# A two-model kernel on one core: scale and shift of the first layer in column blocks, the first three weight tiles opened together

## The chip, the core and the metric

The kernel runs on one core of a Trainium2 chip: TensorE (PE) for matmuls, VectorE (DVE), ScalarE (ACT) and GpSimd (POOL) for elementwise work, SyncE (SP) to issue DMAs; ACT issues DMAs too. The metric is the device time of one execution in microseconds (us). Three runs of the kernel before took 3167.6 to 3170.61 us, with a median of 3168.3 us.

## What is computed

The input x has 512 positions of 1024 features (float32). It goes through two layers of a first block and then two layers of a second block. The change touches only the start of the first layer:

```python
def _layer(x, c, positions, norm_g, w_ada, b_ada, w_in, ...):
    mod = jax.nn.silu(c) @ w_ada + b_ada            # 1024 x 3072, one row of c
    shift, scale, gate = jnp.split(mod, 3, axis=-1)
    h = _rmsnorm(x, norm_g) * (1.0 + scale[:, None, :]) + shift[:, None, :]
    proj = h @ w_in
    (rq, rk, rv, rg, xbc, dt_raw, z, fq, fk, fv, fg, f_raw) = jnp.split(proj, IN_OFFSETS, axis=-1)
    ...
    xbc = jax.nn.silu(_causal_dwconv(xbc, conv_w, conv_b))
    ...
    return x + gate[:, None, :] * out
```

So before the first column of `proj` can be made, the kernel needs x and its root mean square, 4 MB of `w_ada` for scale and another 4 MB for shift (of the 12 MB of this layer), and the first weights of `w_in`. The rest of the net (retention, a chunked state-space scan, attention, feed-forward layers, a recurrent scan, dilated attention) is the same in both kernels.

## The kernel before

Activations lie with features on the partitions, as 8 tiles ("k tiles") of 128 features by 512 positions. A `Linear` streams its weights in pieces of 1024 inputs by 128 outputs (512 KB, `raw`, a ring of 4, issued by SP). Each piece is split in two numbers of lower precision: ACT writes `w_hi` (L403), DVE writes the rest `w_lo` (L412), both in rings of 3 (`AHEAD`). PE then makes one output tile of 128 by 512 with three matmuls for each k tile, op_hi by w_hi, op_lo by w_hi and op_hi by w_lo (L503): 24 matmuls a tile, 16 for tile 0, whose piece is half as wide and carries both halves side by side. A tile is summed in one of four banks (`acc`), which its reader on ACT or DVE has to free.

The opening runs as follows. x comes in two loads. ACT squares it (L970), PE sums the squares over the partitions (L1001) with idle matmuls between them (L1014, 128x512), ACT and DVE make the reciprocal root, and DVE copies it (L745, `rstd`). Scale and shift are summed from 8 chunks of 1 MB (`Modulation`, two k rows in each): DVE adds five of them, row by row (L1132, L1135, 128x1024); PE takes three as 32 columns for each row (L1187, the "direct" chunks); PE turns the sums into columns (L230). DVE then scales x (L1227, 8 tiles), ACT adds the shift and rounds to `op_hi` (L1249), DVE makes `op_lo` (L1235). After the 8 `op_lo` the tiles run one after the other. Tile 0 feeds a chain of small steps of the state-space part ("soft": L1367 to L1466), tiles 1 to 12 a causal convolution, for which ACT copies the bank (L1283, L1286), DVE adds three taps (L1301) and ACT applies Silu (L1290).

Beside these tiles a second `Modulation`, `later`, sums the other vectors that both layers need: 32 rows of 512 KB (`late_ada`), two buffers, loads issued by ACT (L1099), rows added by DVE (L1132, L1135), columns made by PE (L230). It starts a fixed 20 units after the planned start of tile 1.

The order of instructions on each engine is settled when the kernel is built. Every stage yields planned times, and `weave` emits on each engine whatever has the lowest one; engines then run in that order and wait for each other by semaphores. The plan is in its own units, not in us. `Linear` gives each k tile 0.7 units, so tiles are 5.6 units apart.

## Time and profile before

| | kernel before |
|---|---|
| median of 3 runs | 3168.3 us (3167.6 to 3170.61) |
| the profiled execution | 3166.86 us, span 3165.0 us |
| PE busy | 3110.7 us (98%) |
| DVE busy | 1710.2 us (54%) |
| ACT busy | 1210.4 us (38%) |
| chain that ended last | PE 86%, DVE 4%, ACT 3%; L503 alone 72% |
| HBM read | 311.41 MB, 101 GB/s over the span |

The profiled execution is 1.4 us below the median and 1.9 us above its own span. The shares are means over the whole net; the opening is the first 43 us or so, and the stage of the convolution reaches to about 110 us.

### The profile page before, as it was taken

The numbers are of one execution on the slowest core, as the hardware profiler recorded it, in microseconds if no ns is written. First come the engines' busy times: TensorE is split into PE (matmuls) and PEld (weight loads), VectorE is DVE, ScalarE is ACT, GpSimd is POOL, SyncE is SP. The second block draws the span as 40 slices with busy tenths as digits, with TensorE's granted clock in tenths as the row PEclk, the third lists the DMA queues.
The fourth block names the chain that finished last, engine by engine and source line by source line (L and its number), as shares of the span: only waits on it lengthen the run. The fifth ranks groups of instructions, "written<-read, shape, count | busy, mean of one in ns | idle before, by whom it ended". The sixth has DMA issues, their size and how long they took to land.

```text
span 3165.0 us, 43857 instructions
## 1 busy us (share of the span) xinstructions
PE 3110.7 (98%) x18128; PEld 2469.4 (78%) x18128; DVE 1710.2 (54%) x2549; ACT 1210.4 (38%) x1925; POOL 477.6 (15%) x407
## 2 busy tenths in 40 slices
PE   9999999999999999999999999999999999999999
PEld 7776778877777888887777788888878887678887
DVE  7875556845556443447877544435474334554433
ACT  4355534535542422233344432223252224542221
POOL 0022112003110311113321021111011001021110
PEclk9999999999999999999999999999999999999999
DMA  6774233447332333343200133333323333033332
GB/s 259 235 191 139 74 100 127 119 118 172 91 107 64 93 98 99 94 119 97 68 2 2 35 123 107 94 100 94 96 84 100 94 91 92 15 97 99 94 100 80
DMA packets 103497, 321.62 MB, mean 102 GB/s; under 512 B 10488, under 2 KB 26116, under 8 KB 101124
## 3 DMA queue, kind: packets, MB, share of 16 engines
q1 hardware_dynamic: 80564, 275.82, 28.4%
q10 hardware_dynamic: 22736, 43.00, 5.2%
q8 instruction: 145, 2.38, 0.3%
q14 instruction: 52, 0.43, 0.0%
HBM read 311.41 MB, written 9.72 MB: 101 GB/s over the span
## 4 chain that ended last, share of the span: by engine, by line
PE 86%; DVE 4%; ACT 3%; issue 1%; POOL 0%; DMA 0%; ACTq 0%; DVEq 0%; POOLq 0%
PE acc L503 72%; PE acc L1616 1%; PE acc L2639 1%; PE acc L2625 1%; PE aux L1927 1%; PE aux L1938 1%; PE acc L1951 1%; PE acc L2126 1%; PE aux L2115 1%; PE aux L3427 1%; ACT w_hi L403 0%; DVE ssd_ex L1513 0%; DVE w_lo L412 0%; PE aux L230 0%; PE aux L3459 0%
## 5 line engine op out<-in xcount | busy, mean ns | idle before, releaser
L503 PE MATMUL acc<-op_hi,w_hi 128*128 128x512 f32 x2624 | 1068.5, 407 | 5.0 <-ACT conv_sums L1286 2.2
L403 ACT ACTIVATE w_hi<-raw 128x1024 fp32r<-128x1024 f32 (+2 forms) x476 | 493.2, 1037 | 1450.3 <-PE acc L503 1436.0
L503 PE MATMUL acc<-op_lo,w_hi 128*128 128x512 f32 x2624 | 1025.1, 391 | 0.0
L503 PE MATMUL acc<-op_hi,w_lo 128*128 128x512 f32 x2608 | 1017.2, 390 | 0.0
L412 DVE TENSOR_TENSOR w_lo<-raw,w_hi 128x1024 fp32r<-128x1024 f32 (+2 forms) x474 | 575.0, 1213 | 240.2 <-ACT w_hi L403 239.8
L503 PEld LDWEIGHTS acc<-op_hi,w_hi 128*128 128x128 f32 x2624 | 493.6, 188 | 146.1 <-issue 46.5
L503 PEld LDWEIGHTS acc<-op_lo,w_hi 128*128 128x128 f32 x2624 | 494.3, 188 | 105.1 <-issue 9.8
L503 PEld LDWEIGHTS acc<-op_hi,w_lo 128*128 128x128 f32 x2608 | 489.9, 188 | 104.7
L503 PE MATMUL acc<-ffn_hi,w_hi 128*128 128x512 f32 x800 | 311.4, 389 | 0.0
L503 PE MATMUL acc<-ffn_hi,w_lo 128*128 128x512 f32 x800 | 311.2, 389 | 0.0
L503 PE MATMUL acc<-ffn_lo,w_hi 128*128 128x512 f32 x800 | 311.2, 389 | 0.0
L877 POOL TENSOR_TENSOR ffn_gate<-ffn_gate,rstd 128x512 f32<-128x512 f32 x66 | 114.8, 1739 | 796.2 <-ACT ffn_gate L868 796.2
L626 DVE SCALAR_TENSOR_TENSOR x<-acc,x 128x512 f32<-128x512 f32 x112 | 77.4, 691 | 271.2 <-PE acc L503 271.2
L857 DVE TENSOR_TENSOR ffn_product<-ffn_gate,acc 128x512 f32<-128x512 f32 x88 | 60.4, 687 | 254.0 <-PE acc L503 244.7
L503 PEld LDWEIGHTS acc<-ffn_hi,w_lo 128*128 128x128 f32 x800 | 150.2, 188 | 31.5
L503 PEld LDWEIGHTS acc<-ffn_lo,w_hi 128*128 128x128 f32 x800 | 150.2, 188 | 31.0
L503 PEld LDWEIGHTS acc<-ffn_hi,w_hi 128*128 128x128 f32 x800 | 150.2, 188 | 31.0
L852 DVE TENSOR_TENSOR ffn_gate<-acc,rstd 128x512 f32<-128x512 f32 x66 | 45.7, 692 | 168.8 <-PE acc L503 168.7
L1563 POOL TENSOR_TENSOR ssd_ex<-ssd_ex,const 128x256 f32<-128x256 f32 x64 | 57.8, 910 | 332.3 <-DMA ssd_ex<-cum 332.3
L1399 ACT ACTIVATE ssd_ex<-ssd_ex,ssd_ncum 128x512 f32<-128x512 f32 (+3 forms) x128 | 67.0, 553 | 40.1 <-POOL ssd_ex L1563 20.9
L877 POOL TENSOR_TENSOR ffn_gate<-ffn_gate,square_sums 128x512 f32<-128x512 f32 x22 | 39.2, 1780 | 239.4 <-ACT ffn_gate L868 239.4
L1513 DVE TENSOR_TENSOR ssd_ex<-ssd_ex,ssd_cb 128x1024 f32<-128x1024 f32 (+1 forms) x64 | 61.9, 982 | 16.6 <-ACT ssd_ex L1399 16.2
(618 smaller groups left out, 3529.8 us busy)
## 6 DMA issues: line engine op xcount, KB each, us to landing
raw<-in_w SPq DMA_DIRECT2D x436, 512.0 KB, 3.7
late_ada<-in_ada ACTq DMA_DIRECT2D x32, 512.0 KB, 4.0
...
ssd_ex<-cum ACTq DMA_DIRECT2D x16, 512.0 KB, 5.5
...
ada<-in_ada ACTq DMA_DIRECT2D x4, 1024.0 KB, 14.4
ada<-in_ada SPq DMA_DIRECT2D x4, 1024.0 KB, 23.0
...
```

The costliest lines, as they stand in the source:

```text
L403: act.activation(self.w_hi[g % AHEAD][:, 0:k, 0:n], self.raw[s][:, 0:k, 0:n], ACT.Copy).then_inc(self.split_hi.handle, 1)
L412: dve.tensor_tensor(lo, self.raw[g % RING][:, 0:k, 0:n], hi[:, 0:k, 0:n].bitcast(F32), ALU.subtract).then_inc(self.split_done.handle, 1)
L503: mm = pe.matmul(self.bank(s, g), w[:, k, :], a[:, k, 0:s.n], start=(k == 0 and q == 0), stop=(k == k_tiles - 1 and q == len(passes) - 1))
L626: dve.scalar_tensor_tensor(out=x[:, u, :], in0=bank, scalar=self.scale(u), in1=x[:, u, :], op0=ALU.mult, op1=ALU.add).then_inc(core.freed[ ...
L852: dve.tensor_tensor(f.gate[:, slot, :], bank, f.rstd, ALU.mult).then_inc(freed, 1)
L857: dve.tensor_tensor(f.product[:, slot, :], f.gate[:, slot, :], bank, ALU.mult).then_inc(freed, 1)
L877: pool.tensor_tensor(f.gate[:, q % 2, :], f.gate[:, q % 2, :], f.rstd, ALU.mult).then_inc(*f.gated.inc())
L1399: act.activation(self.ex[b][:, e, :], self.ex[b][:, e, :], ACT.Exp, scale=-1.0, bias=self.ncum[:, b, 2 * pair + e:2 * pair + e + 1]).then_ ...
L1513: dve.tensor_tensor(ex, ex, tiled(cb[pair // 4][:, at[b]:at[b] + n], 2), ALU.mult).then_inc(*self.weighted.inc())
L1563: pool.tensor_tensor(ex, ex, tiled(self.core.c("r_neg_k"), 2), ALU.subtract).then_inc(*self.masked.inc())
L1616: mm = pe.matmul(core.acc[2 + pair % 2][e * HD:(e + 1) * HD, b * P:T], self.xdt[:, b, h * SSD_DIM:(h + 1) * SSD_DIM], self.ex[b][:, e, :], ...
L1927: pe.matmul(core.aux[e][:, 0:n], self.q[half[e], j, t * P:(t + 1) * P], self.k[half[e], j, 0:n], start=True, stop=True).then_inc(*self.sco ...
```

## The change

- Scale and shift come in 4 blocks of 256 columns (`FirstGains`), each as one DMA of 1 MB for scale and one for shift, which the host lays out so that a block is contiguous on each partition. PE makes all of shift (32 matmuls of one column for each block); of scale DVE adds six of eight rows (128x256) and PE two, then PE adds DVE's sums.
- `FirstNormIn` scales, rounds and splits two k tiles after each block.
- Tiles 0, 1 and 2 open together: for k tiles 0 to 5, PE runs 2, 3 and 3 matmuls for the three tiles, then the last two k tiles tile by tile. Tiles 1 and 2 count 0.18 instead of 0.7 units for a k tile in the plan, so everything from tile 3 on is planned 2 x 8 x 0.52 = 8.3 units earlier; `later` keeps its start.
- x comes in three loads; DVE adds the eight squares (7 additions of 128x512), so PE sums them with 4 matmuls instead of 32. Ten idle matmuls stand at the start and two ahead of the first products.
- Pieces 0, 1 and 2 are loaded among the blocks (piece 0 by SP, 1 and 2 by ACT). The conv tiles of this layer begin with the bank acc[3] and then alternate two others. The Sqrt table is loaded ahead.

```diff
 class Linear(Stage):
+                if opening and 0 < len(self.tiles) < AHEAD:
+                    step = 0.18
...
+        def opened():
+            core, opening, ready = self.core, self.tiles[:AHEAD], self.tiles[0][0].ready
+            for k in range(KD - 2):
+                for i, (s, u, g, k_tiles, *_) in enumerate(opening):
+                    yield self.opening(k, i)
+                    if k == 0:
+                        pe.wait_ge(core.split_done.handle, g + 1)
+                    if i == 0:
+                        pe.wait_ge(*ready(k))
+                    product(s, g, k, k_tiles)
+            for i, (s, u, g, k_tiles, *_) in enumerate(opening):
+                yield self.opening(KD - 2, i)
+                for k in range(KD - 2, KD):
...
 class Startup(Stage):
-            sp.dma_start(core.x[:, 0:KD // 2, :], ...
+            sp.dma_start(core.x[:, 2:4, :], ...
-            sp.wait_ge(*self.part_landed)
-            for g in range(2):
-                core.load_piece(sp, g)
+            self.gains.load(sp, 0, 0)
+            core.load_piece(sp, 0)
+            for part in range(1, self.gains.parts):
+                self.gains.load(sp, part, 0)
...
+            act.dma_start(core.x[:, 4:8, :], ...
+            act.dma_start(core.x[:, 0:2, :], ...
+            self.gains.load(act, 0, 1)
+            core.load_piece(act, 1)
+            core.load_piece(act, 2)
+            for part in range(1, self.gains.parts):
+                self.gains.load(act, part, 1)
...
-            for i, j in enumerate(LANDING):
-                yield 3.1 + 0.1 * i
-                self.idle(pe)
...
+class FirstGains(Stage):
+    PER, SUMMED = 2, 6
+    AT = (12.0, 15.0, 18.0, 21.0)
...
+        def sums():
+            for part in range(self.parts):
+                yield self.AT[part] - 0.9 if part else 1.0
...
+                dve.wait_ge(*self.landed[part][1].ge(16))
+                slot, out = self.slots[part][1], self.sums[part % 2]
+                for k in range(self.SUMMED):
...
+        def scales():
+            for part in range(self.parts):
+                yield self.AT[part] - 0.95 if part else 5.1
+                pe.wait_ge(*self.landed[part][1].ge(16))
+                products(self.slots[part][1], self.scale_bank, part, range(self.SUMMED, KD), False)
+                yield self.AT[part] - 0.94 if part else 6.8
+                pe.wait_ge(*self.stepped.ge((part + 1) * self.SUMMED))
...
+class FirstNormIn(Stage):
+    def time(self, j, lag, step):
+        part, i = divmod(j, FirstGains.PER)
+        return FirstGains.AT[part] + lag + step * i
...
+    def product_time(self, k, tile):
+        return self.time(k, 0.9, 1.2) + 0.1 * tile
...
+                Segment(NXBC, core.op, self.conv, banks=[core.acc[3], *(banks[::-1] * NXBC)[:NXBC - 1]] if self.l == 0 else banks),
...
-    linear = Linear(core, segments, at=25.0)
+    linear = Linear(core, segments, at=25.0, opening=norm0.product_time)
     later.start = linear.starts[1] + 20.0
-    later.free, later.bank_free = [norm0.src.ge(KD)], [linear.freed_of(0)]
+    later.free, later.bank_free = [norm0.src.ge(KD)], [linear.freed_of(0), linear.freed_of(1)]
```

What this does to the order of instructions shows at three places. The first is PE at the first products. Before, from the last idle matmuls (L1014) on, with the columns of the direct chunks (L1187) and the first product (L503):

```order
L1014 MATMUL aux<-idle_tile 128x512
L1187 MATMUL acc<-cond,ada_75 64x1 [waits ada_landed6]
L1187 MATMUL acc<-cond,ada_75 64x1 x31
L1187 MATMUL acc<-const,ada_sum_78 64x1 [waits ada_step]
L1187 MATMUL acc<-const,ada_sum_78 64x1 x15
L1187 MATMUL acc<-cond,ada_76 64x1 [waits ada_landed7]
L1187 MATMUL acc<-cond,ada_76 64x1 x31
L503 MATMUL acc<-op_hi,w_hi 128x512 [waits norm_lo,split_done]
```

In the changed kernel the products are at L494, the columns at L1277, DVE's sums (`ada_sum`) are added at L1292, and `ada_0_71`, `ada_1_72` are shift and scale of the second block:

```order
L1042 MATMUL aux<-idle_tile 128x512 x2
L494 MATMUL acc<-op_hi,w_hi 128x512 [waits norm_lo,split_done]
...
L494 MATMUL acc<-op_hi,w_hi 128x512 [waits split_done]
...
L494 MATMUL acc<-op_hi,w_lo 128x512
L1277 MATMUL aux<-cond,ada_0_71 64x1 [waits ada_landed2]
L1277 MATMUL aux<-cond,ada_0_71 64x1 x31
L1277 MATMUL aux<-cond,ada_1_72 64x1 [waits ada_landed3]
L1277 MATMUL aux<-cond,ada_1_72 64x1 x7
L1292 MATMUL aux<-const,ada_sum_78 64x1 [waits ada_step]
L1292 MATMUL aux<-const,ada_sum_78 64x1 x3
L494 MATMUL acc<-op_hi,w_hi 128x512 [waits norm_lo]
```

Some products that repeat are left out here. The products of the first k tile now stand ahead of the second block's columns, and those of the second k tile behind them.

The second place is DVE in the changed kernel, from the copy of `rstd` back to the first split and on to the second block:

```order
L412 TENSOR_TENSOR w_hi<-raw,w_hi 128x8x64 [waits split_hi]
L771 COPY rstd<-aux 128x512 [waits rstd_spread]
L1257 TENSOR_TENSOR mod<-aux,vec 128x2 [waits ada_summed,vec_loaded]
L1260 SCALAR_TENSOR_TENSOR gs<-mod,vec 128x2 [waits ada_made]
L1265 TENSOR_TENSOR mod<-aux,vec 128x2 [waits ada_shift_summed]
L1334 SCALAR_TENSOR_TENSOR squares<-x,gs,rstd 128x512 [waits ada_made,rstd_made]
...
L412 TENSOR_TENSOR w_lo<-raw,w_hi 128x1024 [waits split_hi]
L1341 SCALAR_TENSOR_TENSOR op_lo<-squares,mod,op_hi 128x512 [waits norm_hi] x2
L412 TENSOR_TENSOR w_lo<-raw,w_hi 128x1024 [waits split_hi]
L1242 TENSOR_SCALAR ada_sum_78<-ada_1_72,cond 128x256 [waits ada_landed3]
L1245 SCALAR_TENSOR_TENSOR ada_sum_78<-ada_1_72,cond,ada_sum_78 128x256 [waits ada_step] x5
L1257 TENSOR_TENSOR mod<-aux,vec 128x2 [waits ada_summed]
```

The split of piece 0 now stands ahead of the copy of `rstd`, those of pieces 1 and 2 among the first block's tiles, and the sums of a block behind the `op_lo` of the block ahead of it.

The third place is ACT in the stage of the convolution: copies of a bank (L1283 and L1286 before, L1439 and L1442 after), Silu (L1290, L1446), splits (L403), steps of the soft chain, and the first loads of `late_ada`. Before:

```order
L1283 ACTIVATE ssd_in<-acc 128x512 [waits tile_done]
L1286 ACTIVATE conv_sums<-acc,vec 128x512
L1392 ACT_TABLE_LOAD
L1392 ACTIVATE ssd_soft<-ssd_soft 64x512 [waits soft_w]
L1290 ACT_TABLE_LOAD
L1290 ACTIVATE ssd_in<-conv_sums 128x512 [waits conv_summed]
L403 ACTIVATE w_hi<-raw 128x1024 [waits weights_ready1,tile_done]
```

The splits up to that of piece 6 and three pairs of copies stand ahead of the first `late_ada` loads there. After, from the first conv tile's copies on:

```order
L1545 ACTIVATE ssd_soft<-ssd_soft 64x512 [waits soft_z]
L1446 ACT_TABLE_LOAD
L1446 ACTIVATE ssd_in<-conv_sums 128x512 [waits conv_summed]
L1439 ACTIVATE ssd_in<-acc 128x512 [waits tile_done]
L1442 ACTIVATE conv_sums<-acc,vec 128x512
L1548 ACT_TABLE_LOAD
L1548 ACTIVATE ssd_soft<-ssd_soft 64x512 [waits soft_w]
...
L403 ACTIVATE w_hi<-raw 128x1024 [waits weights_ready0,tile_done]
L1129 DMA late_ada_79<-in_ada 128x1024 [waits norm_src]
L1129 DMA late_ada_80<-in_ada 128x1024
```

The Silu of the first conv tile (with a table load) now stands ahead of the second tile's copies, one more table load follows, and the first two `late_ada` loads stand behind the split of piece 8 and four pairs of copies. On DVE two rows of `late_ada` stood ahead of the low split of piece 7, and eight ahead of that of piece 10; now one row stands ahead of that of piece 8, and five ahead of that of piece 10.

## Rows read from the trace of the kernel before

**Rows 1.** Opening, DVE, in order of time: start, us, engine, line, operation, out<-in, count [idle before].
```profile
10.63 0.75 DVE L1132 TENSOR_SCALAR ada_sum<-ada,cond 128x1024 f32<-128x1024 f32 x1 [8.67 <-DMA ada<-in_ada]
11.42 1.28 DVE L1135 SCALAR_TENSOR_TENSOR ada_sum<-ada,cond,ada_sum 128x1024 f32<-128x1024 f32 x1
...
24.15 0.68 DVE L745 COPY rstd<-aux 128x512 f32<-128x512 f32 x1
...
26.92 0.17 DVE L1152 SCALAR_TENSOR_TENSOR gs<-mod,vec 128x8 f32<-128x8 f32 x1
27.20 5.39 DVE L1227 SCALAR_TENSOR_TENSOR squares<-x,gs,rstd 128x512 f32<-128x512 f32 x8
32.52 0.69 DVE L412 TENSOR_TENSOR w_hi<-raw,w_hi 128x512 fp32r<-128x512 f32 x1
...
37.65 5.39 DVE L1235 SCALAR_TENSOR_TENSOR op_lo<-squares,mod,op_hi 128x512 fp32r<-128x512 f32 x8 [0.91 <-ACT op_hi L1249]
42.96 1.22 DVE L412 TENSOR_TENSOR w_lo<-raw,w_hi 128x1024 fp32r<-128x1024 f32 x1
```

**Rows 2.** Stretches: us, then busy time by engine, granted clock, DMA share, GB/s.
```profile
43.00:60.00 17.00, 17.00 (x76) 14.02 (x75) 13.47 (x21) 13.02 (x17) 1.81 (x1) 0.99 0.39 124
60.00:80.00 20.00, 18.98 (x83) 15.16 (x82) 19.58 (x20) 8.42 (x12) 0.00 (x0) 1.00 0.67 211
80.00:100.00 20.00, 17.58 (x96) 13.56 (x95) 19.72 (x24) 8.41 (x12) 0.00 (x0) 0.91 0.77 246
100.00:180.00 80.00, 80.00 (x445) 63.81 (x444) 62.25 (x74) 28.69 (x38) 2.58 (x3) 1.00 0.77 238
```

**Rows 3.** PE in order of time, at the tiles that the sum uses.
```profile
42.09 0.63 PE L503 MATMUL acc<-op_hi,w_hi 128*128 128x512 f32 x1
42.52 0.63 PE L503 MATMUL acc<-op_lo,w_hi 128*128 128x512 f32 x1
...
55.42 0.39 PE L503 MATMUL acc<-op_hi,w_hi 128*128 128x512 f32 x1
55.65 0.39 PE L503 MATMUL acc<-op_lo,w_hi 128*128 128x512 f32 x1
...
92.48 0.63 PE L230 MATMUL acc<-const,late_ada_sum 128*64 128x1 f32 x16 [1.28 <-DVE late_ada_sum L1135]
93.04 0.50 PE L503 MATMUL acc<-op_hi,w_hi 128*128 128x512 f32 x1
...
97.21 0.95 PE L230 MATMUL acc<-const,late_ada_sum 128*64 128x1 f32 x16
...
100.98 0.39 PE L503 MATMUL acc<-op_hi,w_hi 128*128 128x512 f32 x1
...
102.43 0.27 PE L1582 MATMUL aux<-const,ssd_soft 64*128 64x64 f32 x1
...
103.07 0.50 PE L503 MATMUL acc<-op_hi,w_hi 128*128 128x512 f32 x1
```

**Rows 4.** DMA issues between 2.8 and 3.3 us: KB each, us to landing.
```profile
ada<-in_ada SPq DMA_DIRECT2D x1, 1024.0 KB, 17.5
```

**Rows 5.** ACT in order of time: first split, a table load, the first loads of late_ada.
```profile
31.86 0.63 ACT L403 ACTIVATE w_hi<-raw 128x512 fp32r<-128x512 f32 x1 [10.35 <-DMA raw<-in_w]
...
55.02 1.28 ACT L1290 ACT_TABLE_LOAD   x1
...
61.65 0.88 ACTq L1099 DMA_DIRECT2D late_ada<-in_ada  x2
```

**Rows 6.** PE in the opening, in order of time.
```profile
27.69 1.10 PE L1187 MATMUL acc<-cond,ada 128*64 128x1 f32 x32
28.72 1.13 PE L1014 MATMUL aux<-idle_tile 128*128 128x512 f32 x2
...
32.60 2.73 PE L1187 MATMUL acc<-cond,ada 128*64 128x1 f32 x55
...
38.54 0.77 PE L503 MATMUL acc<-op_hi,w_hi 128*128 128x512 f32 x1 [2.01 <-DVE op_lo L1235]
```

**Rows 7.** Stretches of 3 us in the opening, columns as in rows 2.
```profile
30.00:33.00 3.00, 3.00 (x109) 3.00 (x108) 3.00 (x5) 0.63 (x1) 0.00 (x0) 1.00 1.03 403
33.00:36.00 3.00, 2.48 (x51) 2.40 (x49) 0.21 (x1) 1.06 (x1) 0.00 (x0) 0.52 1.02 407
42.00:45.00 3.00, 3.00 (x12) 2.32 (x12) 2.37 (x5) 2.26 (x4) 0.00 (x0) 0.78 0.00 0
```

**Rows 8.** The page's list of DMA issues: KB each, median us to landing.
```profile
late_ada<-in_ada ACTq DMA_DIRECT2D x32, 512.0 KB, 4.0
```

More of the change, by code:

```diff
@@ L484, in pe, with product @@
     def pe(self, pe):
+        def product(s, g, k, k_tiles):
+            core = self.core
+            hi, lo = s.moving
+            w_hi, w_lo = core.w_hi[g % AHEAD], core.w_lo[g % AHEAD]
+            passes = ((w_hi, hi), (w_hi, lo)) if s.side_by_side else ((w_hi, hi), (w_hi, lo), (w_lo, hi))
+            for q, (w, a) in enumerate(passes):
+                mm = pe.matmul(self.bank(s, g), w[:, k, :], a[:, k, 0:s.n],
+                               start=(k == 0 and q == 0), stop=(k == k_tiles - 1 and q == len(passes) - 1))
+            return mm
+        def opened():
[11 more added lines that the diff above has]
+                for k in range(KD - 2, KD):
+                    if i == 0:
+                        pe.wait_ge(*ready(k))
+                    mm = product(s, g, k, k_tiles)
+                mm.then_inc(core.tile_done.handle, 1)
         def matmuls():
             core = self.core
-            for s, u, g, k_tiles, start, _, step in self.tiles:
+            for s, u, g, k_tiles, start, _, step in self.tiles[AHEAD if self.opening else 0:]:
                 yield start
@@ L500, in matmuls @@
                         pe.wait_ge(*s.ready(k))
-                    passes = ((w_hi, hi), (w_hi, lo)) if s.side_by_side else ((w_hi, hi), (w_hi, lo), (w_lo, hi))
-                    for q, (w, a) in enumerate(passes):
-                        mm = pe.matmul(self.bank(s, g), w[:, k, :], a[:, k, 0:s.n],
-                                       start=(k == 0 and q == 0), stop=(k == k_tiles - 1 and q == len(passes) - 1))
+                    mm = product(s, g, k, k_tiles)
                     if s.release and u == s.count - 1 and k < k_tiles - 1:
@@ L507, in matmuls @@
                 mm.then_inc(core.tile_done.handle, 1)
-        return (matmuls(),)
+        return (opened(), matmuls()) if self.opening else (matmuls(),)
     def act(self, act):
@@ L944, in loads @@
             yield 4.0
-            for g in range(2, RING):
+            for g in range(AHEAD, RING):
                 core.load_piece(sp, g)
@@ L1178, in pe @@
         return (columns(),)
-    def direct_rows(self, pe, job, mine):
-        core, m = self.core, len(self.slots)
-        bank = core.acc[2 + job % 2]
-        def column_parts(src, rhs, first, last):
-            for j in range(KD):
-                for rows in (slice(0, HD), slice(HD, P)):
-                    mm = pe.matmul(bank[rows, j:j + 1], src[:, j * P + rows.start:j * P + rows.stop], rhs,
-                                   start=first and j == 0, stop=last and j == KD - 1, skip_group_check=True)
-            return mm
-        for i, c in enumerate(mine):
-            if i == len(mine) - 1:
-                yield self.start + (job + 1) * self.parts * self.pace + 1.0
-                pe.wait_ge(*self.stepped_all(job))
-                column_parts(self.sums[job % len(self.sums)], core.c("ones")[:, 0:1], False, False)
-            yield self.start + (job + 1) * self.parts * self.pace + 0.2 * i + (1.0 if i == len(mine) - 1 else 0.0)
-            pe.wait_ge(*self.landed[c % m].ge(16 * (c // m + 1)))
-            for row in range(self.rows):
-                k = c % self.parts * self.rows + row
-                last = i == len(mine) - 1 and row == self.rows - 1
-                mm = column_parts(self.slots[c % m][:, row, :], core.cond[:, k:k + 1], i == 0 and row == 0, last)
-                if i == 0:
-                    self.idle(pe)
-        mm.then_inc(*self.summed.inc())
@@ L4132, in program @@
     rstd0 = Rstd(core, 4.1, startup.summed.ge(1), core.rstd[:, :], in_bank=True)
-    now = Modulation(core, [(0, 1), (0, 0)], 2, ada("ada", 2, range(0, 64, 8)),
-                     [core.place(f"ada_sum{i}", [P, D], 64 + 4 * i)[:, :] for i in range(2)], startup.cond.ge(1),
-                     at=1.0, pace=2.0, issuer=lambda c: "act" if c in (0, 1, 2, 4) else "sp", direct=(5, 6, 7))
-    now.idle, startup.part_landed = startup.idle, now.landed[5].ge(16)
-    norm0 = NormIn(core, 0, rstd0.ready(), (now.ready(1), now.ready()), at=16.2, shift_late=3.4, ahead=KD, pace=0.7)
+    columns = FirstGains.PER * P
+    gains = [[core.place(f"ada{part}_{kind}", [P, KD, columns], 16 * part + 8 * kind) for kind in range(2)]
+             for part in range(KD // FirstGains.PER)]
+    now = FirstGains(core, gains, [core.place(f"ada_sum{i}", [P, columns], 64 + i)[:, :] for i in range(2)],
+                     startup.cond.ge(1), startup.vec.ge(16))
+    startup.gains = now
+    norm0 = FirstNormIn(core, rstd0.ready(), now)
     later = Modulation(core, [(0, 2), (1, 0), (1, 1), (1, 2)], 1, ada("late_ada", 1, (-52, 72)),
@@ L4411 @@
     lora[HD:P] = a["a_a_up_2"][0]
-    ada = a["w_ada"].reshape(DEPTH, KD, P, 3, D).transpose(0, 3, 2, 1, 4)
+    ada = np.ascontiguousarray(a["w_ada"].reshape(DEPTH, KD, P, 3, D).transpose(0, 3, 2, 1, 4))
+    columns = FirstGains.PER * P
+    for kind in range(2):
+        ada[0, kind] = ada[0, kind].reshape(P, KD, D // columns, columns).transpose(0, 2, 1, 3).reshape(P, KD, D)
     arrays = {
```

186 lines of the change are left out of this document (143 added, 43 removed).

## The prediction, made before the changed kernel ran

> **What bounds the kernel now.** I read the stretches first [rows 2]. From 100 to 180 us PE is busy for 80.00 of 80.00 us; in that stage only work that PE no longer does, or an earlier arrival at it, changes the end. From 60 to 100 us DVE is busy 19.58 and 19.72 of 20 us while PE is not (18.98 and 17.58): here DVE paces the tiles, with the convolution, the splits and the rows of late_ada. Between 43 and 60 us PE is full again. So a gain in the opening counts only if DVE, too, leaves the opening earlier: PE's lead alone would be waited away from 60 to 100 us.
>
> I then read DVE through the opening [rows 1]. It ends its last op_lo at 43.0 us, 37.65 + 5.39, and turns to the split of piece 1 at 42.96. I call this end E. PE's first product is at 38.54 [rows 6], tile 3 starts at 55.42 and tile 10 at 100.98 [rows 3]. By those two marks the forecast is
>
> after = before + (E after - 43.0) + (the way from E to tile 10, after less before) + (PE work that after still has ahead of it at tile 10).
>
> **Term 1, E.** Blocks of shift and scale land while the DMAs run at about 400 GB/s [rows 7], so the last one, with some 12.4 MB (x, vectors, eight blocks, three pieces) at 0.40 MB a us from 3 us on, is there at about 34 us. That is ahead of DVE's turn for it below, so landing binds only the start. The start is set by piece 0. It ends 2 MB and the vectors into SP's queue, where before a block issued at about 2.8 us landed 17.5 us later [rows 4], so at 20.3 us. Then on DVE, in the order shown: ACT's split 0.63 [rows 5], DVE's 0.69, the copy 0.68, three small steps of about 0.17, two tiles scaled at 5.39 / 8 = 0.67 each, the split of piece 1 at 1.22, two op_lo at 0.67, the split of piece 2 at 1.22 [rows 1]. With handovers inside these durations: 20.3 + 0.6 + 0.7 + 0.6 + 0.5 + 1.35 + 1.15 + 1.35 + 1.15 = 27.7 us.
>
> The remaining three blocks are a serial loop. DVE's six rows of 128x256 don't occur before. Bounded by the nearest rows, a row of 1024 takes 1.28 and the first one 0.75 [rows 1]: a quarter of their sum is (0.75 + 5 x 1.28) / 4 = 1.8 us, and with the fixed part of about 0.07 that 512 columns show (2 x 0.67 - 1.28) it is 2.2; a row that cost as much as one of 512 would give 4. I take 2.25. PE, meanwhile, has the product of the block's first k tile (8 matmuls) and then 44 columns. At full clock a matmul starts every 0.23 us [rows 3] and 32 columns take 1.10 [rows 6]: 1.8 + 1.5 = 3.4 us. The product may begin one op_lo (0.67) ahead of DVE's sums, so PE is done 0.5 us after them. Handover 0.3, small steps 0.5, scaled tiles 1.35, op_lo 1.35: 6.25 us a block. The first block's sums end at 27.7 + 2.25 = 29.95, its op_lo at 33.7, and two more blocks give E = 46.2.
>
> Which clock PE has matters, as PE stands in that loop. Before, idle matmuls of 512 columns came until 28.72 + 1.13 us; then only one-column matmuls ran. These kept PE busy for 3.00 of 3.00 us from 30 to 33, and yet the granted clock is 0.52 over the next 3 us, near half, that is 1.2 instead of 2.4 GHz [rows 6, 7]. It came back at about 43.3 us (0.78 over 42 to 45), 4.8 us after the products had begun. After the change nothing of 512 columns stands between the ten idle matmuls at the start and the two ahead of the first product, some 15 us. So I expect half clock at the first products: a matmul every 0.43 us [rows 3], 55 columns in 2.73 [rows 6], 44 in 2.2. The first block's PE arm then ends at 31.6 instead of 30; the next k tiles' products are dense from there, so the clock is back 4.8 us later, at 36.4. Block 2 ends at 42.5 (k tile 2 takes until 37.5, columns until 39.1, then 0.3 + 0.5 + 2.7), block 3 at 48.7.
>
> The Trainium skill says of this (TensorE: Matmul & The Clock Gate, Part 1: The HAM clock gate) that a monitor sets the clock by how busy the PE has recently been. If columns counted as busy by that rule, the clock would hold and E be 46.2; by the rows, where columns did not hold it, E is 48.7.
>
> The other bound is the landing. If SP's queue gets its full half of the bytes, piece 0 lands up to 3.7 us earlier, and E is 42.5 (full clock) or 45 (half clock at first). Four ends, 42.5, 45, 46.2 and 48.7, and no row that decides between them: I take their mean, E = 45.6. Term 1 is +2.6 us. What is hidden here: the squares and their seven additions (7 x 0.68) lie before piece 0 has landed and cost nothing; with piece 0 early they would still end at about 13 us. The 28 matmuls and the idle ones that go from PE's start save nothing, as PE waits there.
>
> **Term 2, from E to tile 10.** Before: 100.98 - 43.0 = 57.9 us. After, tiles 0 to 2 end about 3.5 us behind E (the last products tile by tile), where before that was 55.42, 12.4 behind it. So PE starts this stage about 9 us ahead by E, and DVE and ACT must give it banks. With the order on ACT shown, tile 4 needs a bank that the second conv tile's copies free; these now stand behind the first Silu, which waits for DVE's three taps and a table load of 1.28 us [rows 5], and one more load follows. I worked through copies, taps, Silu and splits in the printed order by the durations above and get starts of tiles 3 to 10 at E + 3.7, 11.4, 19.7, 26.8, 34.3, 43.9, 50.9 and 57.6. The longest step, 9.6 us, is the first row of late_ada: its load is issued behind the split of piece 8 (before behind that of piece 6, at 61.65 [rows 5]), takes 4.0 us [rows 8], and DVE stands still for it ahead of the split of piece 8 and the taps. On the other side DVE has three rows fewer to add ahead of the split of piece 10 (five against eight, 1.28 each, 3.8 us), and the splits of pieces 1 and 2 (2.4 us) lie ahead of E. Waits of about 11 us on DVE against the 3.5 or so of before (43 to 60 us, 17 - 13.47) [rows 2] eat what was saved. Term 2 is 57.6 - 57.9 = -0.3 us. Its bounds: with no more waiting on DVE than before, 50 instead of 57.6, so -7.9; if the gaps of 2 us a tile drop PE's clock, +2.
>
> **Term 3, what is left.** late_ada stands 36 matmuls later against the tiles. Before, the first vector's columns are made at 92.48 and 97.21, ahead of tile 10's start; after, they come 12 and 24 matmuls behind it. Sixteen columns hold PE for about 0.56 us (92.48 to 93.04), so two groups add 1.1. And they need the eighth row of late_ada, which by the same hand count DVE ends at E + 62.4; PE would be there at E + 57.6 + 12 x 0.23 = 60.3 and waits 2.1 us (before it waited 1.28 at that place [rows 3]). Together +3.2. The eight transposes at 102.43 to 103.07 [rows 3] move too, but lie behind tile 10's start in both. After that PE is full; DVE has 80 - 62.25 = 17.75 us to spare from 100 to 180 us [rows 2], enough for the late rows that moved (up to five, 6.4 us). From the heads on the order is the same.
>
> **Sum.** 2.6 - 0.3 + 3.2 = +5.5 us. On the profiled execution's 3166.9 that is 3172.4, and on the median of the runs, 1.4 above it, 3173.8; I predict 3173.5.
>
> **The rivals.** About 0.2%, or 6.3 us, is what a measurement here can tell from no change.
>
> A, the half clock in the opening makes it slower. Place: PE in the blocks' loop. E = 48.7 gives +5.7 - 0.3 + 3.2 = +8.6, 3177 by the median; with clock drops at the gaps of term 2 it is +10.6, and with PE waiting at the last late_ada columns, which now stand beside the first heads, up to +13. It decides from E = 46.4 on. For it: the clock that fell while only columns ran. Against: the products come in denser groups here, and piece 0 may land early.
>
> B, the lead stays and it gets faster. Piece 0 lands early and the blocks are bound by landing alone, E is 41, and DVE does not wait for the first late_ada rows, nor PE for their columns: -2.0 - 7.9 + 1.1 = -8.8, 3159.5. For it: DVE hardly idled from 60 to 100 us, and three rows less there are 3.8 us. Against: the load's place in ACT's order, behind the split of piece 8.
>
> C, opening and stage nearly cancel. E = 42.5, with terms 2 and 3 as above: -0.5 - 0.3 + 3.2 = +2.4, 3170.7. For it: SP's and ACT's queues start with nearly the same bytes.
>
> **How the numbers follow.** My forecast (E from 44 to 46.4, +3.9 to +6.3, 3172 to 3174.6) has 0.36, A 0.35, B 0.20, C 0.09. Forecast and C lie within 0.2%: 0.45 same; 0.35 slower; 0.20 faster. Leaving a tenth on either side, the range goes from B's 3160 to A's far end, 3182.
>
> **What would show it.** Piece 0's split on ACT at 20 to 21 us, PE's first product near 26 to 28 at half clock, the last op_lo at 45 to 46, tile 3 about 3.7 us behind it, a wait of DVE for late_ada of some 4 us, tile 10 near 103, and PE full from there to 180. Wrong would be a last op_lo before 43, or no wait of DVE for late_ada and tile 10 less than 52 us behind E.

## The result and the profile after

The changed kernel takes 3187.3 us (median of 4 runs, 3183.6 to 3188.0) against 3168.0 of the kernel before beside it: a ratio of 1.0057, with a 95% interval from 1.0045 to 1.0069. That is about 19 us or 0.6% slower, outside the predicted range (3160 to 3182) and beyond the farthest point of rival A. The profiled execution took 3188.0 us, 21 us more than that of before.

The tile starts, read as in [rows 3], show where the loss arises. All later sections use this table. E is the end of the last op_lo.

| us | before | after | difference |
|---|---|---|---|
| first product | 38.5 | 26.8 | -11.8 |
| E | 43.0 | 51.7 | +8.6 |
| tile 3 | 55.4 | 55.3 | -0.1 |
| tile 10 | 101.0 | 106.6 | +5.7 |
| tile 11 | 107.8 | 119.9 | +12.1 |
| end of the last row of late_ada | 172.7 | 194.8 | +22.1 |
| tile 21 | 173.7 | 186.7 | +12.9 |
| tile 31 | 247.5 | 267.5 | +20.0 |
| last matmul of the linears | 3161.5 | 3182.7 | +21.2 |

The products begin 11.8 us earlier, as the change says; by tile 3 that lead is gone, and from there on the kernel is behind. 20 of the 21 us are lost before tile 31. The stretches of the changed kernel answer to [rows 2] (us, then busy time of PE, PEld, DVE, ACT, POOL, then the granted clock, the DMA share, GB/s):

```profile
43.00:60.00 17.00, 17.00 (x141) 13.76 (x140) 11.29 (x24) 10.08 (x14) 1.81 (x1) 0.86 0.15 38
60.00:80.00 20.00, 16.16 (x63) 12.35 (x62) 15.38 (x17) 11.08 (x15) 0.00 (x0) 0.91 0.24 75
80.00:100.00 20.00, 15.08 (x65) 11.61 (x64) 17.34 (x21) 8.41 (x12) 0.00 (x0) 1.00 0.70 217
100.00:180.00 80.00, 75.65 (x411) 59.64 (x412) 65.45 (x79) 24.11 (x33) 0.00 (x0) 0.96 0.71 237
```

From 60 to 100 us PE is busy 31.2 instead of 36.6 of 40 us, and DVE 32.7 instead of 39.3: neither is full, they wait for each other and for transfers. And PE is no longer full from 100 to 180 us (75.65 of 80).

The opening on DVE answers to [rows 1] (start, us, engine, line, operation, out<-in, count, idle time before and what ended it). L1242 and L1245 are the row sums, L1257 is the first step that needs PE's columns:

```profile
28.35 0.35 DVE L1242 TENSOR_SCALAR ada_sum<-ada,cond 128x256 f32<-128x256 f32 x1
28.74 2.57 DVE L1245 SCALAR_TENSOR_TENSOR ada_sum<-ada,cond,ada_sum 128x256 f32<-128x256 f32 x5
32.18 0.16 DVE L1257 TENSOR_TENSOR mod<-aux,vec 128x2 f32<-128x2 f32 x1 [0.88 <-PE aux L1292]
...
39.75 0.16 DVE L1257 TENSOR_TENSOR mod<-aux,vec 128x2 f32<-128x2 f32 x1 [1.35 <-PE aux L1292]
...
43.01 0.35 DVE L1242 TENSOR_SCALAR ada_sum<-ada,cond 128x256 f32<-128x256 f32 x1
43.39 2.57 DVE L1245 SCALAR_TENSOR_TENSOR ada_sum<-ada,cond,ada_sum 128x256 f32<-128x256 f32 x5
48.34 0.16 DVE L1257 TENSOR_TENSOR mod<-aux,vec 128x2 f32<-128x2 f32 x1 [2.37 <-PE aux L1292]
...
50.27 1.41 DVE L1341 SCALAR_TENSOR_TENSOR op_lo<-squares,mod,op_hi 128x512 fp32r<-128x512 f32 x2
```

The six sums take 2.9 us a block, and behind them DVE waits for PE, longer in each block. On PE, in the columns of [rows 6], the third of the serial blocks reads:

```profile
45.31 2.55 PE L1277 MATMUL aux<-cond,ada 128*64 128x1 f32 x80
47.72 0.57 PE L1292 MATMUL aux<-const,ada_sum 128*64 128x1 f32 x8
```

Here is a first mistake to learn from. The order shows 40 column matmuls and 4 for DVE's sums; the trace shows 80 and 8. Each of these float32 matmuls is two passes in the trace. The row of 32 passes in 1.10 us, [rows 6], was 16 matmuls, which the printed order of the kernel before shows too (x31 and one more in its order, 64 in its trace).

Behind the opening, PE stands at the first late vector's columns and then runs at half clock (the same columns):

```profile
109.26 0.39 PE L494 MATMUL acc<-op_hi,w_lo 128*128 128x512 f32 x1
112.92 1.02 PE L230 MATMUL acc<-const,late_ada_sum 128*64 128x1 f32 x16 [3.28 <-DVE late_ada_sum L1163]
113.88 0.79 PE L494 MATMUL acc<-op_hi,w_hi 128*128 128x512 f32 x1
114.47 0.63 PE L494 MATMUL acc<-op_lo,w_hi 128*128 128x512 f32 x1
114.89 0.63 PE L494 MATMUL acc<-op_hi,w_lo 128*128 128x512 f32 x1
```

The wait is 3.28 us instead of 1.28 [rows 3], and the twelve matmuls behind it start 0.43 us apart instead of 0.23: 2.4 us more. These and the two groups of columns (1.7 us), less the 1.2 us of other small matmuls that tile 10 held before, are nearly all of the 6.4 us that tile 10 takes longer. The next loss is in the heads of the state-space part, the stage that PE enters at L1772 in tile 21. DVE's rows of late_ada (the late rows) now stand among the heads' own steps (L1669):

```profile
187.41 1.28 DVE L1163 SCALAR_TENSOR_TENSOR square_sums<-late_ada,cond,square_sums 128x1024 f32<-128x1024 f32 x1 [3.67 <-DMA late_ada<-in_ada]
...
193.54 1.28 DVE L1163 SCALAR_TENSOR_TENSOR square_sums<-late_ada,cond,square_sums 128x1024 f32<-128x1024 f32 x1
194.74 0.95 DVE L1669 TENSOR_TENSOR ssd_ex<-ssd_ex,ssd_cb 128x768 f32<-128x768 f32 x1
...
204.66 0.43 DVE L1057 CAST ang<-cos 128x512 f32<-128x512 int32 x1 [4.22 <-DMA cos<-in_positions]
```

Before, the last row ended at 172.7 us, ahead of the first head at 180.2, and the wait of 4.2 us for the positions, which is planned behind late_ada, ended at 184.4. Now the heads begin at 193.8, the last row ends at 194.8, and that wait ends at 204.7, well inside the heads. PE waits 2.4 us there (1.50 and 0.90), and the loss grows from 12.9 us at tile 21 to 15.3 at tile 24; at tile 29 it is 13.8.

The largest step comes only then: 6.2 us in tiles 29 and 30. The angles made from the positions are planned a fixed distance behind late_ada, so they moved with it. ACT loads a table for their cosine (L1018) and then another for the heads' exponentials (L1555). Both loads now stand behind a split that waits for PE and ahead of a head's exponentials; DVE waits for these and PE for DVE, and the clock is at half from 255.8 to 262.7 us:

```profile
247.24 1.06 ACT L403 ACTIVATE w_hi<-raw 128x1024 fp32r<-128x1024 f32 x1 [4.73 <-PE acc L494]
248.32 1.28 ACT L1018 ACT_TABLE_LOAD   x1
249.61 0.63 ACT L1018 ACTIVATE cos<-cos 128x512 f32<-128x512 f32 x1
250.26 1.28 ACT L1555 ACT_TABLE_LOAD   x1
...
252.93 1.23 DVE L1669 TENSOR_TENSOR ssd_ex<-ssd_ex,ssd_cb 128x1024 f32<-128x1024 f32 x1 [3.37 <-ACT ssd_ex L1555]
254.30 1.08 PE L1772 MATMUL acc<-ssd_ex,squares 128*64 128x512 f32 x4 [2.30 <-DVE ssd_ex L1669]
256.61 1.54 PE L1772 MATMUL acc<-ssd_ex,squares 128*64 128x384 f32 x4 [1.24 <-DVE ssd_ex L1669]
```

Before, the first of these loads and the cosine stood ahead of such a split, and PE did not wait at that place:

```profile
222.91 1.28 ACT L985 ACT_TABLE_LOAD   x1
224.91 0.63 ACT L985 ACTIVATE cos<-cos 128x512 f32<-128x512 f32 x1 [0.71 <-DVE cos L1047]
225.44 1.04 ACT L403 ACTIVATE w_hi<-raw 128x1024 fp32r<-128x1024 f32 x1
226.50 1.28 ACT L1399 ACT_TABLE_LOAD   x1
```

PE's waits from 100 us to the end of the heads (engine and line, what it waited for, us in total, times, longest):

```profile
PE acc L1772 <- DVE ssd_ex L1669: 6.2, 5, 2.3
PE acc L230 <- DVE late_ada_sum L1163: 3.3, 1, 3.3
PE acc L494 <- ACT conv_sums L1442: 2.4, 2, 1.3
```

For the kernel before the same view has one line, the heads, with 2.9 us.

### The profile page after: what moved, and what is told of

Read it like the earlier page. It is cut to its first block, busy times and chain, and to the rows that moved or that the text cites. A ratio compares the mean times of both kernels' runs of the same rounds, so it can differ in the third digit from the quotient of the medians.

```text
span 3186.2 us, 43966 instructions
## 1 busy us (share of the span) xinstructions
PE 3117.2 (98%) x18160; PEld 2470.6 (78%) x18160; DVE 1711.5 (54%) x2579; ACT 1210.7 (38%) x1927; POOL 480.2 (15%) x407
## 4 chain that ended last, share of the span: by engine, by line
PE 86%; DVE 4%; ACT 3%; issue 1%; POOL 0%; DMA 0%; ACTq 0%; DVEq 0%; POOLq 0%
PE acc L494 72%; PE acc L1772 1%; PE acc L2795 1%; PE acc L2781 1%; PE aux L2083 1%; PE aux L2094 1%; PE acc L2107 1%; PE acc L2282 1%; PE aux L2271 1%; PE aux L3583 1%; DVE w_lo L412 1%; ACT w_hi L403 0%; PE aux L230 0%; DVE ssd_ex L1669 0%; PE aux L3615 0%
## 5 line engine op out<-in xcount | busy, mean ns | idle before, releaser
L494 PE MATMUL acc<-op_hi,w_hi 128*128 128x512 f32 x2624 | 1072.4, 409 | 11.8 <-ACT conv_sums L1442 7.7
L403 ACT ACTIVATE w_hi<-raw 128x1024 fp32r<-128x1024 f32 (+2 forms) x476 | 493.2, 1036 | 1468.3 <-PE acc L494 1464.1
L494 PE MATMUL acc<-op_lo,w_hi 128*128 128x512 f32 x2624 | 1027.4, 392 | 0.0
L494 PE MATMUL acc<-op_hi,w_lo 128*128 128x512 f32 x2608 | 1020.2, 391 | 0.0
L494 PEld LDWEIGHTS acc<-op_hi,w_hi 128*128 128x128 f32 x2624 | 495.0, 189 | 157.9 <-issue 49.9
L494 PEld LDWEIGHTS acc<-op_lo,w_hi 128*128 128x128 f32 x2624 | 495.7, 189 | 105.4 <-issue 9.8
L494 PEld LDWEIGHTS acc<-op_hi,w_lo 128*128 128x128 f32 x2608 | 491.6, 188 | 105.5
L494 PE MATMUL acc<-ffn_hi,w_hi 128*128 128x512 f32 x800 | 311.6, 389 | 0.0
L494 PE MATMUL acc<-ffn_hi,w_lo 128*128 128x512 f32 x800 | 311.4, 389 | 0.0
L494 PE MATMUL acc<-ffn_lo,w_hi 128*128 128x512 f32 x800 | 311.3, 389 | 0.0
L494 PEld LDWEIGHTS acc<-ffn_hi,w_hi 128*128 128x128 f32 x800 | 150.2, 188 | 31.3
L494 PEld LDWEIGHTS acc<-ffn_hi,w_lo 128*128 128x128 f32 x800 | 150.2, 188 | 31.1
L494 PEld LDWEIGHTS acc<-ffn_lo,w_hi 128*128 128x128 f32 x800 | 150.2, 188 | 31.1
L878 DVE TENSOR_TENSOR ffn_gate<-acc,rstd 128x512 f32<-128x512 f32 x66 | 45.6, 691 | 168.8 <-PE acc L494 168.7
L1555 ACT ACTIVATE ssd_ex<-ssd_ex,ssd_ncum 128x512 f32<-128x512 f32 (+3 forms) x128 | 66.7, 553 | 42.2 <-POOL ssd_ex L1719 24.0
L711 POOL TENSOR_TENSOR square_sums<-square_sums,squares 128x512 f32<-128x512 f32 x35 | 57.3, 1637 | 91.9 <-ACT squares L690 91.9
```

The costliest lines, as they stand in the source:

```text
L403: act.activation(self.w_hi[g % AHEAD][:, 0:k, 0:n], self.raw[s][:, 0:k, 0:n], ACT.Copy).then_inc(self.split_hi.handle, 1)
L494: mm = pe.matmul(self.bank(s, g), w[:, k, :], a[:, k, 0:s.n], start=(k == 0 and q == 0), stop=(k == k_tiles - 1 and q == len(passes) - 1))
L711: pool.tensor_tensor(core.ss[i][:, :], core.ss[i][:, :], src, ALU.add).then_inc(*self.summed.inc())
L878: dve.tensor_tensor(f.gate[:, slot, :], bank, f.rstd, ALU.mult).then_inc(freed, 1)
L1555: act.activation(self.ex[b][:, e, :], self.ex[b][:, e, :], ACT.Exp, scale=-1.0, bias=self.ncum[:, b, 2 * pair + e:2 * pair + e + 1]).then_ ...
```

## The experiments

Two questions: what made the opening 8.6 us longer, and what costs the other 11 or so behind it. The theories were these. Theory 1: the place of late_ada against the tiles costs by itself. (An edit of its start moves its rows and, with them, the angle steps planned behind them; no run here moves one without the other.) Theory 2: the blocks form a loop between DVE and PE that is longer than I worked out. Theory 3: what counts is when DVE leaves the opening, not when PE starts. The table has E, the end of the last row of late_ada and the start of tile 31 from one profiled execution each, and the ratio to the kernel before from all runs. "Late" says where late_ada stands against the tiles: as before, or 36 matmuls later as in the changed kernel.

| run | late | E | last late row | tile 31 | ratio (95%) |
|---|---|---|---|---|---|
| before | as before | 43.0 | 172.7 | 247.5 | 1 |
| after | later | 51.7 | 194.8 | 267.5 | 1.0057 (1.0045 to 1.0069) |
| e1_late_back | as before | 53.6 | 181.5 | 260.8 | 1.0038 (1.0023 to 1.0053) |
| e5_late_later_before | later | 42.7 | 184.6 | 253.5 | 1.0029 (1.0018 to 1.0039) |
| e3_shift_ahead | later | 54.6 | 194.5 | 266.3 | 1.0054 (1.0039 to 1.0069) |
| e4_one_by_one | as before | 49.0 | 177.5 | 254.6 | 1.0018 (1.0009 to 1.0028) |
| g2_fewer_sums | as before | 52.3 | 179.7 | 255.8 | 1.0031 (1.0019 to 1.0042) |
| g3_few_shift | later | 47.4 | 191.2 | 265.0 | 1.0054 (1.0036 to 1.0072) |
| g4_late_earlier_before | earlier | 43.9 | 169.8 | 254.8 | 1.0014 (1.0005 to 1.0023) |
| h1_few_shift_late_back | as before | 48.9 | 178.5 | 255.2 | 1.0025 (1.0016 to 1.0034) |
| k2_split1_early_before | as before | 44.5 | 173.3 | 251.0 | 0.9998 (0.9989 to 1.0007) |
| k1_split1_idle_before | as before | 44.3 | 173.5 | 252.1 | 1.0001 (0.9992 to 1.0010) |
| i1_few_sums | as before | 43.9 | 172.7 | 249.6 | 0.9998 (0.9988 to 1.0007) |

**late_ada put back.**

```diff
-    later.start = linear.starts[1] + 20.0
+    later.start = linear.starts[1] + 11.7
```

> The changed kernel with the later modulation starting 8.3 units earlier, so that its rows stand against the tiles as in the kernel before; opening unchanged. Theory 1 (of the 19 us lost, about 8.6 are lost in the opening, where the last op_lo ends at 51.7 instead of 43.0, and the rest behind it because the rows of late_ada come 36 matmuls later against the tiles: the 3.3 us wait at their columns, the half clock after it, the longer waits in the heads): last op_lo stays near 51.7, the wait at the columns near 109 us goes, and the time falls by 8 to 12 us to 3175 to 3179. Rival (the loss behind the opening comes from the opening alone, by PE's lead and the conv order on ScalarE): within 3 us of the changed kernel, 3184 to 3190.

Measured: 3181.8 us, 5.6 less than the changed kernel. The rival is out, and the gain is smaller than expected by the time, though not by the trace: in the profiled execution tile 31 starts 6.7 us earlier although E came 1.9 us later (same opening, other stretches of half clock). Tiles 29 and 30 take as long as before, 14.3 us against 20.5 in the changed kernel. PE's waits from 100 us on:

```profile
PE acc L1772 <- DVE ssd_ex L1669: 3.7, 5, 1.5
PE acc L494 <- ACT conv_sums L1442: 2.2, 2, 1.3
PE acc L230 <- DVE late_ada_sum L1163: 1.1, 1, 1.1
```

The wait at the columns is down to 1.1 us and that in the heads from 6.2 to 3.7.

**late_ada put later in the kernel before.**

```diff
-    later.start = linear.starts[1] + 20.0
+    later.start = linear.starts[1] + 28.3
```

> The kernel before with nothing but the later modulation started 8.3 units later. Theory 1 (the place of late_ada costs by itself): 8 to 12 us slower than before, 3176 to 3180, with a wait at the columns of the first late vector and longer waits in the heads. Rival (it costs only because the opening is late): within 2 us of before, 3166 to 3170.

Measured: 3178.5 us, 1.0029 of before. With an opening that ends where it did (42.7), tile 31 starts 6.0 us later. The rows on DVE show the same picture as in the changed kernel, late rows among the steps of the heads (L1513) and the wait for the positions behind them:

```profile
177.17 1.28 DVE L1135 SCALAR_TENSOR_TENSOR square_sums<-late_ada,cond,square_sums 128x1024 f32<-128x1024 f32 x1 [5.08 <-DMA late_ada<-in_ada]
...
183.33 1.28 DVE L1135 SCALAR_TENSOR_TENSOR square_sums<-late_ada,cond,square_sums 128x1024 f32<-128x1024 f32 x1
184.52 0.95 DVE L1513 TENSOR_TENSOR ssd_ex<-ssd_ex,ssd_cb 128x768 f32<-128x768 f32 x1
...
194.89 0.43 DVE L1029 CAST ang<-cos 128x512 f32<-128x512 int32 x1 [4.08 <-DMA cos<-in_positions]
```

So theory 1 holds, and the place of late_ada, with the angle steps behind it, costs 6 us by the trace and 9 by the time, alone. Of the 6.0 us, 4.0 are lost in tile 21, at the first head (a wait of 3.3 us, and half clock with it), and only 1.5 in tiles 29 and 30, where the clock did not fall here. The 6.2 us that the changed kernel loses there, 4.9 in e3 and 6.1 in g3, come only where the new opening and the later late_ada meet.

**Shift columns one block ahead.**

```diff
-                yield self.AT[part] - 1.0 if part else 5.0
+                yield (self.AT[part - 1] - 0.93 if part > 1 else self.AT[part] - 1.0) if part else 5.0
```

> The changed kernel with the shift columns of blocks 2 and 3 placed one block ahead on TensorE, directly behind the columns of the block before and ahead of its products (their loads land at 30.8 and 34.6 us, before that place). Theory 2 (the serial loop of the opening stands on TensorE: the 44 columns of a block take 2.9 us, as each is two passes, and they stand between a block's products and the sums that VectorE waits for): VectorE's waits at the sums of blocks 2 and 3 (1.35 and 2.37 us) fall under 0.6 each, the last op_lo ends 2 to 4 us earlier, at 48 to 49.5, and the time falls by about as much, to 3183 to 3186. Rival (half clock or landing sets the loop): last op_lo within 1 us of 51.7, time within 1.5 us of the changed kernel.

Measured: 3186.0 us, and the last op_lo at 54.6, later by 3. This expectation missed. The columns of block 2 ran at 32.15 us as meant, but behind them the clock was at half (31.2 to 41.5 us) and the products of two k tiles with it:

```profile
32.15 3.56 PE L1277 MATMUL aux<-cond,ada 128*64 128x1 f32 x64
35.65 0.80 PE L494 MATMUL acc<-op_hi,w_hi 128*128 128x512 f32 x1
36.24 0.63 PE L494 MATMUL acc<-op_lo,w_hi 128*128 128x512 f32 x1
```

More columns in a row had let the clock fall, and DVE's longest wait at the sums grew to 4.6 us. The columns' own price stays open in this run, since order and clock changed together.

**Tiles 0 to 2 one after the other.** `linear = Linear(core, segments, at=25.0)` without `opening`, another bank for shift and two waits that guard the banks; the blocks, the loads and the squares stay, and late_ada stands as before.

> The changed kernel with tiles 0 to 2 run one after the other behind all columns and planned as before (0.7 units a k tile), so that the column blocks, the three loads of x and the squares stay; a shift bank is another one and two waits guard the banks. Theory 3 (what counts is when VectorE leaves the opening, and the order of late_ada; TensorE's lead of some 10 us at the first products is waited away): last op_lo at 46 to 49, tile 3 about 60, no wait at the late columns, time 3170 to 3176. Rival (TensorE's early products are worth their time): first products 15 to 20 us later than in the changed kernel, time 3190 or more.

Measured: 3175.2 us, E at 49.0, tile 3 at 62.8. PE's first product came at 45.6, 19 us later than in the changed kernel, and the kernel was 12 us faster. Part of that is late_ada's old place; against e1, which has it too, e4 is 6.5 us faster. PE's early products were worth nothing here. A block on DVE:

```profile
35.12 0.34 DVE L1242 TENSOR_SCALAR ada_sum<-ada,cond 128x256 f32<-128x256 f32 x1
35.50 2.57 DVE L1245 SCALAR_TENSOR_TENSOR ada_sum<-ada,cond,ada_sum 128x256 f32<-128x256 f32 x5
38.76 0.16 DVE L1257 TENSOR_TENSOR mod<-aux,vec 128x2 f32<-128x2 f32 x1 [0.69 <-PE aux L1294]
...
42.03 0.35 DVE L1242 TENSOR_SCALAR ada_sum<-ada,cond 128x256 f32<-128x256 f32 x1
```

And PE's columns of one block, and those of DVE's sums in the next:

```profile
38.57 4.41 PE L1277 MATMUL aux<-cond,ada 128*64 128x1 f32 x80
45.03 0.59 PE L1294 MATMUL aux<-const,ada_sum 128*64 128x1 f32 x8 [2.05 <-DVE ada_sum L1245]
```

The last row shows PE waiting 2.05 us for DVE, and DVE goes round in 6.9 us (35.12 to 42.03) with only 0.7 of handover. So DVE's own loop, without any product on PE, already brings E to 49.0, 6.0 of the 8.6 us, although the clock was at half from 27.2 to 51.1 us; the products on PE, with the columns behind them, add the other 2.7.

**Fewer sums on DVE, more columns on PE.** As e4, with `PER, SUMMED = 2, 3` and one idle matmul a block on PE.

> The kernel with tiles 0 to 2 one by one behind all columns, and in each block only 3 instead of 6 scale rows on VectorE (the other 5 on TensorE), with one idle matmul a block on TensorE to hold its clock. Theory 2 as the last runs left it (VectorE's serial loop sets the opening: 6.9 us a block, of which the six row sums are 2.9; TensorE's part is the smaller one): 1.5 us a block less on VectorE, the last op_lo at 43.5 to 45.5 instead of 49.0, time 4 to 5 us below the 3175 of the one-by-one kernel, 3169 to 3172, near the kernel before. Rival (TensorE's columns or its clock set the loop, so that more of them make it longer): last op_lo at 48 or later, time 3174 or more.

Measured: 3177.8 us, E at 52.3. The rival came true. 104 passes at half clock take 5.7 us and the idle matmul 2.1, in spite of which the clock stayed at half from 31.3 to 51.8 us; PE's part, 8.1 us a block, now set the loop and DVE waited 3.4 us in a block. Work that DVE gives up is not free on PE there.

**Fewer sums, nothing in their place.** As e4, with four of the six rows left out in blocks 1 to 3.

> The kernel with tiles 0 to 2 one by one (last op_lo at 49.0), with four of the six scale rows that VectorE adds left out in blocks 1 to 3 and nothing put on TensorE for them (its output is not the reference's). Theory 2, now with both arms (a block takes as long as the longer of VectorE's loop, 6.9 us with six rows, and TensorE's 80 passes and what it waits for, some 5.0 to 5.5 us at half clock): four rows are 2.06 us, so VectorE's loop falls to 4.8 and TensorE's decides; last op_lo at 43.5 to 45, time 3169 to 3172. Rival (the landing of the last blocks, at 34.6 us, or the clock sets the end): last op_lo at 47 or later, time 3173 or more.

Measured: 3170.7 us, the same as before beside it (3171.4), E at 43.9. Blocks took 4.8 to 5.0 us, with both arms nearly equal. So a DVE loop shorter by 2.06 us a block moves E by 5.2 us and the time by 4.6 (6.3 if each is taken against the kernel before beside it); the landing at 34.6 us was not the limit. Theory 2 holds for DVE's side.

**Few shift columns, with late_ada later and in its old place.**

```diff
-                mm = products(self.slots[part][0], self.shift_banks[part % 2], part, range(KD), True)
+                mm = products(self.slots[part][0], self.shift_banks[part % 2], part, range(KD if part == 0 else 1), True)
```

> The changed kernel with 7 of 8 rows of the shift columns left out in blocks 1 to 3 (56 of 64 passes a block, 1.8 us at full clock), so its output is not the reference's. Theory 2: TensorE's columns are the part of the opening that lies above VectorE's loop (6.9 us a block, last op_lo 49.0): last op_lo at 48.5 to 50, waits of VectorE at the sums about 0.7 each, time 2 to 3 us below the changed kernel. Rival (the products that stand ahead of the columns, or the half clock, set it): last op_lo at 51 or later.

Measured: E at 47.4, earlier than expected, as DVE waits only 0.5 us a block and the loop is DVE's 6.7; 3.1 of the 4.2 us lie in the blocks, the rest is an earlier start of the first one. But the time of two runs is 3185.8 us, within 2 of the changed kernel, which I had not expected. At tile 21 this run is 6.5 us ahead of the changed kernel, at tile 23 only 2.3: PE waits 4.4 us at the first head, among the late rows, and the clock is at half from 188.4 to 195.2. At tile 31 2.5 us are left. The second run adds the edit of e1.

> The changed kernel with both single edits so far: the later modulation 8.3 units earlier, and 7 of 8 rows of the shift columns left out in blocks 1 to 3 (its output is not the reference's). Alone the first gave 3181.8, the second 3185.8, of 3187.3. Theory 1, second form (with late_ada late, the chain of its rows sets when the heads end, 265 to 267.5 us at tile 31 whether the opening ends at 47.4 or at 54.6; only with late_ada in its old place does an earlier end of the opening count): the two are more than additive, tile 31 at 252 to 256, time 3173 to 3177. Rival (two independent costs that add up): 3180 to 3182.

Measured: 3177.5 us, tile 31 at 255.2. The sum of the two single gains would give 3180, or 258.3 at tile 31; the trace lies where the theory put it (252 to 256), the time a little above its range (3173 to 3177) and below the rival's. That the two gains are more than additive is not shown: E of e1 came 1.9 us later with the same opening, and without that the sum is 256.4; in time, the intervals of g3 and h1 are wider than the difference. With late_ada later, tile 31 started at 267.5, 266.3 and 265.0 whether E was 51.7, 54.6 or 47.4. With late_ada in its old place E of 43.9, 48.9, 49.0, 52.3 and 53.6 gave 249.6, 255.2, 254.6, 255.8 and 260.8. So an earlier end of the opening counts roughly one for one while the late rows do not end inside the heads, and less when they do.

**Three attempts on the kernel before.** An earlier late_ada (20.0 to 14.4):

> The kernel before with the later modulation started one tile (5.6 units) earlier. Theory 1 (the place of late_ada has a price that grows the later it stands): the waits at the late columns and in the heads (1.3 and 2.9 us) shrink, 1 to 4 us faster than before, 3164 to 3167. Rival (VectorE has no room from 60 to 100 us, so rows added there make the tiles longer by 1.3 us each): 1 to 4 us slower, 3170 to 3173.

Measured: 3174.0 us, slower by 0.14%, the rival's direction and beyond its range. Tile 31 came 7.3 us later; part of that is the clock, which fell three times behind the opening (at 75.6, 215.6 and 232.6 us) and once before. What places it so well where it was is not settled by this. The split of piece 1 in DVE's gap (`yield 25.6` to `yield 19.0` ahead of it), alone and with one more idle matmul:

> The kernel before with the low split of weight piece 1 ahead of the shift vector on VectorE, in the 3.4 us in which it waits for TensorE's columns (piece 1 lands at 33.1, its high part is ready at 34.2). Theory 3 (VectorE's work behind the opening counts one for one while it paces the tiles, 60 to 100 us): 1.2 us of it go, 0.5 to 1.5 us faster, 3166.5 to 3168. Rival (TensorE's banks or the late rows take the gain back): no change within 0.5 us.

> The same, and one more idle matmul on TensorE between the direct chunks, which costs about 1.1 us there and should hold its clock at full speed while the last 32 columns run (3.4 us at half clock before, some 2.0 at full). Theory 2 on the clock: the last op_lo about 0.8 us earlier, 1 to 3 us below the kernel before, 3165.5 to 3167.5. Rival (the clock falls all the same, later): the last op_lo 1.1 us later, time at or above that of the kernel before.

Measured: 3169.4 and 3170.0 us beside 3169.9, no difference. In the second the clock fell all the same, 1.4 us later, and E was 44.3. No version here beats the kernel before.

## Why the prediction was wrong

It named the places up to the heads, gave the opening and the columns too small a price, and declared everything from the heads on free.

1. **Landing, right.** Piece 0 landed at 19.6 us against 20.3, the last block at 34.6 against 34, and DVE began the serial blocks at 28.35 against 27.7. Yet the forecast then averaged in two ends with an earlier landing, against the row it had. Without them the mean of 46.2 and 48.7 was 47.5. The averaging was worth 1.9 us of error.

2. **Term 1, the loop, wrong in size.** Forecast 6.25 us a block; measured 7.1, 7.6 and 8.7 (28.35, 35.45, 43.01 to the end at 51.7). Two prices failed. Six row sums were put at 2.25 us and took 2.9: a row of 256 took 0.51 us, 40% of the 1.28 of a row four times as long [rows 1]. My fixed part of 0.07 came from eight scaled tiles that follow each other every 0.67 us and do not wait for each other; one of them lasts 0.75 in the same trace, so they overlap, while each row of a sum waits for the one before it. With 0.75 the same sum gives a fixed part of 0.22, and 0.485 for a row of 256, which is what one lasts in the trace after. And 44 columns were put at 1.5 us at full clock and took 2.9 (2.50 and 0.38 in the second block, at full clock), since a float32 column is two passes. The Trainium skill has a rule that fits the first (VectorE: DVE Perf Modes, the section on the TRN2 errata): an operation from SBUF pays a fixed extra latency per instruction, so many small tiles pay it each time. The rows agree: 0.51 against 0.32, a quarter of 1.28.

3. **The clock, half right.** Half clock stood ahead of the first products, as expected, and was back at 27.1 us, 9 us before the time I gave. Then it fell twice inside the loop (40.8 to 44.2, 47.6 to 51.0), which I had not expected. So rival A has the direction and the place, but half clock is not the main cause: e4 had it through all its blocks, and there PE still waited 2.05 us a block for DVE. And PE being busy did not keep the clock up: in this stretch of e4 PE was busy with columns for 4.47 of 4.50 us, while the granted clock was 0.50:

```profile
31.60:36.10 4.50, 4.47 (x84) 4.39 (x84) 4.01 (x10) 1.38 (x2) 0.00 (x0) 0.50 1.02 401
```

The rule on the clock gate that the prediction weighed (the Trainium skill, TensorE: Matmul & The Clock Gate, Part 1: The HAM clock gate), by which work on PE lifts the clock, differs from this row if busy time counts as work; the measurement decides.

4. **Term 2, right in mechanism.** From E to tile 10 took 55.0 us, forecast 57.6. PE's lead was waited away. DVE waited for the first late row, 2.2 us and 1.2 in a second place, forecast 4.0.

5. **Term 3, wrong.** The wait at the columns was 3.3 us, forecast 2.1, and behind it the clock fell, a further 2.4 us. Above all, the sentence "From the heads on the order is the same" failed: the loss grew from 12.1 us at tile 11 to 20.0 at tile 31. DVE's late rows, double-buffered and paced by their loads, ended 22 us later and came to stand with the wait for the positions among the heads. On ACT, the cosine and its table loads came between a head's split and its exponentials. Of the 7.9 us, 6.2 are lost there, in tiles 29 and 30: 3.5 us of waits on PE and the half clock behind them. That it comes from the edit of late_ada is shown by e1, where it is gone; how much the rows and how much the angle steps cost is not separated. I counted DVE's spare 17.75 us [rows 2] as room for the rows, though the idle time in that stretch is mostly DVE waiting for the loads of those very rows. Late in A's far end this stood as a possibility ("PE waiting at the last late_ada columns"), and A's far end went from +10.6 to +13 for it, 2.4 us; e5 puts the whole place of late_ada at 6.0.

Summed: +8.6 for E instead of +2.6, -2.9 instead of -0.3 to tile 10, +6.4 instead of +3.2 at tile 10, and +7.9 instead of nothing up to tile 31; +20.0 instead of +5.5.
